# Three layer norms: inverse root by square root and reciprocal, in place of logarithm and exponential

**Profile.** One profiled execution on the slowest core, in us unless ns is written; L12 is line 12 of the kernel. 1 busy time (PEld: TensorE's weight loads), 2 busy tenths in 40 slices (PEclk: granted clock), 3 DMA queues, 4 the chain that ended last, 5 costly groups with the idle time before them and its releaser, 6 DMA issues.

```text
span 2236.2 us, 56085 instructions
## 1 busy us (share of the span) xinstructions
PE 2143.9 (96%) x24686; PEld 1587.3 (71%) x24686; DVE 1177.1 (53%) x1581; ACT 913.5 (41%) x1196; POOL 179.7 (8%) x181
## 2 busy tenths in 40 slices
PE   8999999899999989999999899999999899989997
PEld 4577667688888747888888778953895399449843
DVE  3544595522233386666666539830982198129812
ACT  3422013522222185555555327720771177027600
POOL 2100272100000002200000100000000000000000
PEclk9999999999999999999999999999999999999999
DMA  8466406333322341111110258999999999999996
GB/s 292 153 225 235 160 1 184 118 94 94 95 94 101 99 153 35 35 35 35 35 35 26 80 202 317 366 363 407 406 407 398 407 407 407 403 406 407 407 405 259
DMA packets 220597, 491.19 MB, mean 220 GB/s; under 512 B 14631, under 2 KB 107711, under 8 KB 220095
## 3 DMA queue, kind: packets, MB, share of 16 engines
q1 hardware_dynamic: 218974, 482.44, 58.0%
q10 hardware_dynamic: 1442, 6.06, 0.8%
HBM read 486.37 MB, written 2.10 MB: 218 GB/s over the span
## 4 chain that ended last, share of the span: by engine, by line
PE 80%; DVE 5%; DMA 5%; SPq 4%; ACT 3%; issue 2%; POOL 0%; ACTq 0%; DVEq 0%
PE bank L1778 13%; PE bank L1809 7%; PE bank L1863 5%; SPq L919 4%; DMA expert_w<-in_moe_w_dram 4%; PE bank L1245 4%; PE bank L1246 4%; PE bank L1247 4%; PE bank L1151 2%; PE bank L1413 2%; PE bank L1122 2%; PE bank L1124 2%; PE bank L1123 2%; PE bank L1377 2%; PE bank L1262 2%
## 5 line engine op out<-in xcount | busy, mean ns | idle before, releaser
L3247 DVE TENSOR_TENSOR w_low<-expert_w,w_high 128x1792 fp32r<-128x1792 f32 (+1 forms) x192 | 383.8, 2023 | 43.2 <-ACT w_high L2420 41.5
L2420 ACT CAST w_high<-expert_w 128x1792 fp32r<-128x1792 f32 (+1 forms) x192 | 324.8, 1699 | 106.2 <-PE bank L1778 71.3
L1863 PE MATMUL bank<-expert_w,arena 128*64 128x448 f32 x1024 | 199.1, 541 | 1.5 <-DMA expert_w<-in_moe_w_dram 1.3
L1863 PEld LDWEIGHTS bank<-expert_w,arena 128*64 128x64 f32 x1024 | 72.3, 137 | 117.8 <-issue 116.7
L1778 PE MATMUL bank<-w_high,xg_high 128*128 128x448 f32 x512 | 147.0, 368 | 8.0 <-DVE xg_low L3237 7.7
L1778 PE MATMUL bank<-w_high,xg_low 128*128 128x448 f32 x512 | 145.1, 365 | 0.0
L1778 PE MATMUL bank<-w_low,xg_high 128*128 128x448 f32 x512 | 145.0, 364 | 0.0
L1245 PE MATMUL bank<-u_high,ring_high 128*128 128x512 f32 x352 | 138.7, 394 | 2.0 <-DVE u_low L2888 1.9
L1246 PE MATMUL bank<-u_low,ring_high 128*128 128x512 f32 x352 | 137.9, 392 | 0.0
L1247 PE MATMUL bank<-u_high,ring_low 128*128 128x512 f32 x352 | 137.6, 391 | 0.0
L2467 ACT ACTIVATE arena<-bank 128x448 f32<-128x448 f32 x16 | 8.7, 545 | 259.8 <-PE bank L1863 259.8
(11 more groups left out here) (454 smaller groups left out, 4208.6 us busy)
## 6 DMA issues: line engine op xcount, KB each, us to landing
expert_w<-in_moe_w_dram SPq DMA_DIRECT2D x128, 1792.0 KB, 18.6
expert_w<-in_moe_w_dram SPq DMA_DIRECT2D x32, 2048.0 KB, 19.3
arena<-in_mod_w_dram SPq DMA_DIRECT2D x48, 1024.0 KB, 8.6
expert_w<-in_moe_w_dram SPq DMA_DIRECT2D x32, 1536.0 KB, 18.9
arena<-in_ffn_w_dram SPq DMA_DIRECT2D x44, 512.0 KB, 5.0
arena<-in_hy_w_in_dram SPq DMA_DIRECT2D x12, 1024.0 KB, 5.3
arena<-in_rw_w_rkv_dram SPq DMA_DIRECT2D x48, 256.0 KB, 2.9
arena<-in_ffn_w_dram SPq DMA_DIRECT2D x11, 1024.0 KB, 4.8
```

The lines of the kernel that those rows point to most:

```text
L1863: last = pe.matmul(b[hd(v), 0:EH], small_x[:, k, :], w[:, kk, v * EH:v * EH + EH], start=(k == 0), stop=(k == KT - 1))
L2420: act.copy(high_piece(kind, n), piece(kind, ering[q % ERN], n // 2, n % 2))\
L3247: dve.tensor_tensor(piece(kind, low[s], n // 2, n % 2), piece(kind, ering[s], n // 2, n % 2), high_piece(kind, n).bitcast(F32), ALU.subtract)\
```

**Starting point.**

| | us |
| --- | --- |
| median of 3 runs (lowest, highest) | 2230.41 (2229.41, 2232.9) |
| span of the profiled execution | 2236.2 |
| TensorE busy | 2143.9 (96%) |
| VectorE busy | 1177.1 (53%) |
| ScalarE busy | 913.5 (41%) |
| the three norms' Ln passes start at | 405.38, 791.25, 1330.96 |

**Reference program.**

```python
def layer_norm(x, g, b):
    xf = x.astype(F32)
    xc = xf - jnp.mean(xf, -1, keepdims=True)
    var = jnp.mean(xc * xc, -1, keepdims=True)
    return (xc * lax.rsqrt(var + LN_EPS) * g.astype(F32) + b.astype(F32)).astype(x.dtype)
...
        hx = layer_norm(ALPHA * hx + g1x * yx, ln_g[i, 0], ln_b[i, 0])
        fx = channel_mixer(hx * (1.0 + sc2x) + sh2x, i, ffn_w13, ffn_w2, moe_router, moe_w13, moe_w2)
        hx = layer_norm(ALPHA * hx + g2x * fx, ln_g[i, 1], ln_b[i, 1])
```

**Modification.**

`ln_root` stores the square root of the variance plus epsilon in `std` and signals `ln_std`. VectorE waits for that, writes the reciprocal to `rstd`, waits for its own write, and scales as before. `ready_log` becomes `ready_root`.

```diff
-            def ready_log():
-                act.activation(eps[:, 4:5], eps[:, 0:1], ACT.Ln)
+            def ready_root():
+                act.activation(eps[:, 4:5], eps[:, 0:1], ACT.Sqrt)
...
             def ln_root(n, width=T):
                 act.wait_ge(sem("ln_var"), n)
-                link(act.activation(std[:, 0:width], bank[ln_banks(n)[1]][:, 0:width], ACT.Ln, bias=eps[:, 0:1]))
-                act.activation(rstd[:, 0:width], std[:, 0:width], ACT.Exp, scale=-0.5).then_inc(sem("ln_rstd"), 1)
+                act.activation(std[:, 0:width], bank[ln_banks(n)[1]][:, 0:width], ACT.Sqrt, bias=eps[:, 0:1])\
+                    .then_inc(sem("ln_std"), 1)
...
+            def invert_std(n, width=T):
+                dve.wait_ge(sem("ln_std"), n)
+                link(dve.reciprocal(rstd[:, 0:width], std[:, 0:width]))
+
...
-            dve.wait_ge(sem("ln_rstd"), 1)
+            invert_std(1)
...
-            dve.wait_ge(sem("ln_rstd"), 2)
+            invert_std(2)
...
-            dve.wait_ge(sem("ln_rstd"), 3)
             dve.wait_ge(sem("ln_centred"), 24)
+            invert_std(3, SEQ)
```

More of the change, by code:

```diff
@@ L2126, in _ @@
                     upper(0)
-            ready_log()
+            ready_root()
             ln_squares(1)
```

**Outcome.** Run time stayed within half a per cent, up by 0.36%.

Over 17 runs the changed kernel took 2234.29 us (2229.61 to 2244.09), the kernel before 2228.33 us (2224.59 to 2232.9) over 17. The ratio is 1.0036 with a 95% interval of 1.0027 to 1.0045: 8.0 us slower (6.0 to 10.0); the two medians by themselves lie 6.0 us apart. The profiled execution of the changed kernel is the slowest of its 17 (2244.09 us, mean granted clock 0.983, where the median run has 0.987), and the span of before's profile is longer than any of the 17 times of that kernel, so what is added up from the two traces tells where time goes and not the median to a tenth. In the profile the span went from 2236.2 to 2242.3 us, VectorE's busy time from 1177.1 to 1184.8 us, ScalarE's from 913.5 to 910.8.

A forecast was written before the change was run, and what follows sets the result against it. The prediction took each norm's serial chain across TensorE, ScalarE and VectorE to set the end. It summed 2.6 + 0 + 0.8 + 0.7 = 4.1 us over 2230.4 to 2234.5 us, 8 times in 10 between 2228.5 and 2239.

The forecast's parts named there:

- The chain is on the path: All three norms: the serial chain from closing the variance through ScalarE and VectorE to TensorE sets the end; first norm's 2.76 us.
- The reciprocal is slow: First two norms, VectorE: 512 elements take 3.2 us, between 2.2 and 4.3; chain 4.05 us, 1.3 longer, twice.
- the third: Third norm, half as wide: reciprocal of about 1.7 us replaces 1.28 of load and 0.4 of exponential, about zero.
- The strongest way to not slower: Norms: reciprocal streams in about 0.65 us, each norm wins about 1.3, two loads give 1.5 back; 2228.0 us.
- The router's load: Router's exponential after the third norm: needs a 1.28 us table load, about 0.7 counted, as VectorE has a little slack.
- The tanh's load: Tanh after the second norm: needs a 1.28 us table load after the square root, about 0.8 counted.
- The time and the chances: Whole kernel: 2234.5 us; faster by over 0.2% 0.06, within 0.2% 0.52, slower by over 0.2% 0.42.

**Why the prediction was right on the path, partly lucky on the time, and half the size short.**

The main cause of the 8.0 us (6.0 to 10.0) is twofold, and the two halves were measured apart. With the reciprocals kept and the table loads hidden under them the kernel was 3.6 us slower than before (1.3 to 5.8); with logarithm and exponential kept and only the two table loads brought back it was 4.7 us slower (2.7 to 6.7). Together that is 8.3; with intervals of some 2 us to either side, that the two add up is no finer than that.

- **The chain is on the path (right).** The prediction had it that all of the norm's chain delays the end. With the reciprocal of the first two norms taken twice, the scaling and TensorE's first product behind it both moved by 3.39 us, the length of one more reciprocal with its hand-over.
- **The reciprocal is slow (right, slightly small).** It was put at 3.2 us, the middle between two extrapolations from rows of one and two elements; it took 3.35. The norm grew by 1.49 us where 1.3 was forecast, the third by 0.13 where zero was. The strongest way to not slower, a reciprocal that streams in 0.65 us, is ruled out by that row.
- **The router's load (right, nearly).** 0.7 us was forecast, 0.9 came.
- **The tanh's load (the step that failed).** Of its 1.28 us only 0.8 were counted, with no reason from the rows for leaving out the rest: ScalarE was shown without idle time ahead of the tanh. It cost 1.4 us in full. And behind it stood a second loss that wasn't in the sum at all: TensorE waited longer (1.63 us in place of 0.24), and some 15 us later its granted clock fell from 1.00 to 0.50, so that 128 small products took 3.50 us in place of 2.10. That made 1.55 us more. That the load brings the fall is likely and not shown. The kernels agree on the pairing: the clock fell behind the tanh in all three that have the load there, and in neither of the two that have none; but where it fell, and its price, varied (0.5 us with the loads alone, where it came right behind the wait). Against it stands that one such fall more or less is also seen where the work is the same: ahead of the router the clock fell to about 0.5 in the kernel before (0.54 at 1336 to 1338 us) and stayed at 1.00 in the kernel with the loads alone, and that one gained 1.4 us between the third norm and the products behind it (line 1719). Over all runs the mean granted clock was 0.990 for the kernel before (21 runs) and 0.987 for the changed one (17), which fits more time at the low clock but doesn't tell where. What ties the fall to the wait was not tried on its own: TensorE was not kept busy in the gap with the load left in place.
- **The time and the chances.** 2234.5 us was forecast and 2234.29 measured, but that this agrees to 0.2 us is luck: the kernel before took 2228.33 us over 17 runs and not 2230.41 as over its first three, and that hid 2 us of the missing size. The move is 8.0 us where 4.1 was forecast, and the whole interval of the ratio lies above 0.2%, where less weight (0.42) had been put than on no change (0.52).

Two parts of the traces are not the change's. The products behind the first norm run at a low clock at first in every kernel, and lost 0.6 to 0.8 us against the profile of before in all of them, also where the first norm was left as it was. And the last stage, which moves 406 GB/s, gave back about 3 us of the shift in the profile of after, but 2.5 to 3.6 us in the profiles of the experiments too, so this points to the one execution of before having ended late.

**What to carry to other kernels.**

A reciprocal of a full tile on VectorE is no cheap pass: 6.25 ns per element and partition here, five times a plain pass of the same width, so it pays only where the statistic is narrow, as in this kernel's last norm (164 ns for one element). Before a function is swapped on ScalarE, look for the next functions that live on the table it leaves behind: of three loads that the change took out of the norms two came back further on, one of them where ScalarE had no idle time. Where such a load can't be avoided, give it a place in which ScalarE waits anyway: one column's worth of the next function, issued while VectorE divided, took away 4.4 of the 8.0 us by the two ratios (8.0 - 3.6), and 3.1 us by the two medians (2234.29, 2231.20).

**What the runs showed of the hardware.**

The square root costs what the logarithm costs, 0.69 us for 128x512, and every table load in these traces took 1283 ns. A reciprocal of 128x512 on VectorE takes 3.35 us, one of 128x256 1.75. Behind a wait of TensorE that was 1.4 us longer the granted clock went to 0.50, for about 3 us, and 128 small products that took 2.10 us at 1.00 took 3.50; that the wait was the reason is not shown.
